# A hybrid two-layer trunk: another order of ring chunks, expert lists, first gathers and norm sums

**Profiler page.** The page is one execution under the profiler, slowest core; times in us unless marked ns, Lnnn a source line. Parts: engine busy times, 40 slices in busy tenths (PEclk is TensorE's granted clock), DMA queues, the critical chain, the costliest instruction groups (busy, mean ns, idle before and its releaser), DMA issues.

```text
span 1457.7 us, 21438 instructions
## 1 busy us (share of the span) xinstructions
PE 1289.8 (88%) x7908; PEld 822.3 (56%) x7908; DVE 609.1 (42%) x1507; ACT 394.9 (27%) x823; POOL 304.2 (21%) x291
## 2 busy tenths in 40 slices
PE   4879998989986999998859998999999679779986
PEld 2445577764455665555734675555564456445546
DVE  3996734563073231113530025888810732301126
ACT  4215113222040112221400123676610411112212
POOL 5001300000011233322527265000000032223330
PEclk7989999798996899999979999999999769889999
DMA  8754314236197879977495634000001637989851
GB/s 229 228 173 62 78 58 145 87 123 195 58 303 322 328 289 337 341 261 260 56 149 184 193 125 161 14 1 2 1 30 58 231 100 278 385 333 324 296 207 58
DMA packets 129535, 257.36 MB, mean 177 GB/s; under 512 B 20183, under 2 KB 102475, under 8 KB 114444
## 3 DMA queue, kind: packets, MB, share of 16 engines
q1 hardware_dynamic: 98176, 188.76, 38.0%
q0 software_dynamic: 25296, 47.18, 12.5%
q10 hardware_dynamic: 5964, 20.07, 3.4%
HBM read 319.22 MB, written 22.55 MB: 234 GB/s over the span
## 4 chain that ended last, share of the span: by engine, by line
PE 68%; DVE 13%; DMA 7%; ACT 6%; issue 4%; POOL 1%; ACTq 1%; DVEq 0%; POOLq 0%
PE bank L887 15%; PE bank L558 10%; PE bank L758 8%; PE bank L905 7%; PE bank L544 4%; DMA arena<-in_e_w_up,arena 3%; ACT arena L1462 2%; PE bank L876 2%; PE bank L1071 2%; PE bank L701 2%; PE bank L1042 2%; DMA arena<-in_n_w_in 2%; PE bank L1054 2%; PE bank L956 1%; PE bank L778 1%
## 5 line engine op out<-in xcount | busy, mean ns | idle before, releaser
L887 PE MATMUL bank<-arena 128*64 x1024 | 240.5, 395 | 24.8 <-DMA arena<-in_e_w_up,arena 18.7
L889 PE MATMUL bank<-arena 128*64 128x256 f32 x1024 | 240.5, 395 | 0.0
L887 PEld LDWEIGHTS bank<-arena 128*64 128x64 f32 x1024 | 143.6, 143 | 106.6 <-issue 38.4
L558 PE MATMUL bank<-arena 128*128 128x512 f32 x320 | 140.1, 598 | 17.2 <-DMA arena<-in_n_w_in 17.2
L889 PEld LDWEIGHTS bank<-arena 128*64 128x64 f32 x1024 | 143.6, 143 | 0.0
L2081 DVE SCALAR_TENSOR_TENSOR arena<-bank,arena 128x256 f32<-128x256 f32 x32 | 15.5, 484 | 273.0 <-ACT arena L1375 272.8
L905 PE MATMUL bank<-arena 128*64 x256 | 115.3, 593 | 4.9 <-issue 4.9
L758 PE MATMUL bank<-arena 128*128 128x512 f32 x256 | 115.6, 608 | 0.8 <-ACT arena L1331 0.8
L907 PE MATMUL bank<-arena 128*64 128x512 f32 x256 | 115.3, 593 | 0.0
L558 PEld LDWEIGHTS bank<-arena 128*128 128x128 f32 x320 | 61.0, 192 | 93.2 <-issue 75.2
L2355 POOL MEMSET arena<- 128x4096 f32 x2 | 7.0, 3508 | 388.6 <-DVEq L1494 234.6
(11 more groups left out here) (490 smaller groups left out, 2322.0 us busy)
## 6 DMA issues: line engine op xcount, KB each, us to landing
arena<-in_ada_w SPq DMA_DIRECT2D x48, 1024.0 KB, 6.0
arena<-in_e_w_gate SPq DMA_DIRECT2D x32, 1024.0 KB, 5.1
arena<-in_e_w_up SPq DMA_DIRECT2D x32, 1024.0 KB, 7.1
arena<-in_e_w_down SPq DMA_DIRECT2D x32, 1024.0 KB, 8.4
expert_rows<-arena ACTq DMA_DIRECT2D x30, 512.0 KB, 7.7
arena<-in_a_w_in SPq DMA_DIRECT2D x10, 1024.0 KB, 9.6
arena<-in_n_w_in SPq DMA_DIRECT2D x10, 1024.0 KB, 6.2
arena<-in_a_w_out SPq DMA_DIRECT2D x4, 1024.0 KB, 7.0
```

Of the source, the lines that this page charges most:

```text
L558: last = mm(bank(stage, i)[:, :], chunk(kind, m, c)[:, k, j * P:(j + 1) * P], hT[:, k, :], start=(k == 0), stop=(k == KD - 1))
L887: mm(b[0:HS, CC * n:CC * n + CC], xgT[:, e % 2, k, 0:HS], w2[:, CC * k:CC * k + CC], start=(k == 0), stop=(k == KD - 1), skip_group_check= ...
L889: last = mm(b[HS:P, CC * n:CC * n + CC], xgT[:, e % 2, k, HS:P], chunk(w, l, e)[:, k, :], start=(k == 0), stop=(k == KD - 1), skip_group_c ...
```

**Starting point.**

| what | before |
|---|---|
| median of 3 runs (lowest to highest) | 1460.05 us (1459.51 to 1461.03) |
| the profiled execution's own time | 1459.43 us |
| its span | 1457.7 us |
| mean granted TensorE clock, as a share of full speed | 0.922 |
| TensorE matmul busy | 1289.8 us (88%) |
| VectorE busy | 609.1 us (42%) |
| ScalarE busy | 394.9 us (27%) |
| GpSimd busy | 304.2 us (21%) |
| chain that ended last: PE, DVE, DMA, ACT | 68%, 13%, 7%, 6% |

**Computes.**

```
mod = einsum(silu(c), ada_w) + ada_b            # shift, scale, gate of every norm
for layer in 0, 1:
    h = rmsnorm(x) * g * (1 + scale) + shift
    y = mlstm_s5_mixer(h)  if layer == 0 else  nsa_mixer(h)   # projections h @ w_in, ...
    x = x + gate * y
    h = rmsnorm(x) * g * (1 + scale) + shift
    # top-1 of 4 groups, top-2 of its 4 experts; 16 experts of hidden width 256
    y = sum over experts of  gate_e * (silu(h @ w_gate[e]) * (h @ w_up[e])) @ w_down[e]
    x = x + gate * y
out = rmsnorm(x) * final_g
```

**Patch.** It has four parts. The two key and value chunks of the compressed branch stand first in the order of layer 1's chunks. The lists of the experts from unit 2 on are made one at every second unit, two units ahead, where before they were made at every unit from the start until all were there. GpSimd gathers the rows of unit 0 before it waits for the second weights' index and gathers the first of them. The sums of squares behind the experts follow each tile's matmuls one tile behind, not two.

```diff
 for _e in range(NI2 + 1):
-    MOE_ORDER += [("gu", 0), ("i", 0)] * (_e == 0) + [("i", _e + 1)] * (_e + 1 < PAIRS)
+    MOE_ORDER += [("gu", 0)] * (_e == 0) + [("i", _e // 2)] * (_e % 2 == 0 and _e // 2 < PAIRS)
     MOE_ORDER += [(k, _e + 1) for k in ("x0", "x1") if _e + 1 < NI2] + [("ht", _e - 1)] * (_e > 0)
     MOE_ORDER += [("gu", _e)] * (0 < _e < NI2) + [(k, _e - 1) for k in ("y0", "y1") if _e]
...
-L1_CHUNKS = [("nin", 0, 4), ("ada", 3, 0), ("nin", 0, 5), ("ada", 3, 1), ("nin", 0, 0), ("ada", 3, 2), ("nin", 0, 1),
+L1_CHUNKS = [("nin", 0, 4), ("nin", 0, 5), ("ada", 3, 0), ("nin", 0, 0), ("ada", 3, 1), ("ada", 3, 2), ("nin", 0, 1),
              ("ada", 3, 3), ("ada", 3, 4), ("nin", 0, 2), ("ada", 3, 5), ("nin", 0, 3), ("cw", 0, 0), ("cw", 0, 1),
...
-                    if 2 <= t < NT + 2:
-                        st, u = f"norm{2 * l + 2}", t - 2
+                    if 1 <= t < NT + 1:
+                        st, u = f"norm{2 * l + 2}", t - 1
                         wait_bank(pe, st, u)
                         pe.wait_ge(S["sq_tile"], NT * l + u + 1)
...
+                rows(0)
                 pool.wait_ge(S["xa_ready"], l + 1)
                 second("eg", 0)
-                rows(0)
                 second("eu", 0)
                 rows(1)
```

**Effect.** The kernel now needs 0.68% less time.

The changed kernel took 1450.82 us (median of 4 executions, 1448.94 to 1454.21) beside 1460.54 us before (1459.51 to 1462.85). The ratio is 0.9932, with a 95% interval from 0.9911 to 0.9952: it is 9.9 us faster, with an interval of 7.0 to 13.0 us. The profiled execution was the slowest of the four (1454.21 us, span 1452.5 us), so the spans of the two profiles differ by 5.2 us only.

The account below looks back on a forecast made before the run. TensorE was taken to set the end nearly everywhere, except where it waits. The terms -5 (ring order), -5 and -3.5 (norm sums), +2 (lists), -0.5 (first rows) sum to -12 us: 1448 us, range 1441 to 1456.

Parts of the forecast that it names:

- The ring's order: Layer 1's query chunks: with the keys leading, the 17.2 us wait goes, new waits come; queries end about 5 us earlier.
- a new one came for the second chunk: Layer 1's queries: a new TensorE wait of about 8 us, numbered query chunk 1 in the prediction.
- the third chunk's wait: Layer 1's queries: a new 5 us wait for query chunk 2, whose slot GpSimd's ada sum frees.
- The norm sums in layer 0: Behind layer 0's experts: first sum about 3.6 us earlier, second no longer behind the last tile; 5 us less.
- The norm sums in layer 1: Behind layer 1's experts: sums one tile behind, about 3.5 us less.
- The lists: Experts of both layers: the same seven lists per layer, 1.88 us each, moved later; about +2 us.
- The step that they cost where they had been hidden in a wait: Experts: some lists ran inside three waits for gathered weights, 18.7 us in all; moved out they cost.
- Layer 1 was forecast with the wrong sign: Layer 1's experts: the same seven lists per layer, moved later, cost time; about +2 us for the lists in sum.
- lists that come just before their gathers delay them: Experts: lists arrive just before their gathers, which then start up to 1 us later.
- The first rows ahead: Unit 0's rows, gathered ahead of the second weights: about -0.5 us.

**Why the prediction held in sum and not in its parts.**

The kernel became 9.9 us faster, from 1460.54 to 1450.82 us, because of two of the four parts: the key chunks at the head of the ring and the sums of squares one tile earlier. With the ring's order alone the kernel took 1454.18 us and with the norm sums alone 1453.33 us, both beside 1460.77 us before; with both of them and nothing else it took 1445.57 us beside 1461.38 us. That is 5.7 us each and 15.3 us together. The other two parts brought nothing that could be measured or cost time. The stretches named below are read from eight profiles: before, after, each part alone, the ring's order with the norm sums, and everything but the moved first gather.

- *The ring's order, forecast at 5 us.* TensorE idled 17.2 us ahead of the first query chunk, whose slot was one of the keys'. That wait went, as forecast, and a new one came for the second chunk: 9.7 us, forecast at 8. For the third chunk 5 us were forecast and 0.4 us were found, because the second chunk, 9.7 us late and then 1.4 us slower than the first, put off the need for the third until just before it came (at 787.34 us, 5.2 us after GpSimd's sum of ada chunk 2 had freed its slot). The forecast added two waits of which one runs inside the other: in the three profiles with ring order and norm sums the third chunk's wait is 0.2 to 0.4 us, and with the ring's order alone there is none. From the first key matmul to the compression the four kernels with the new order take 98.9 to 99.5 us, the four with the old one 106.2 to 107.7 us: 7.4 us between the means. The mechanism was right, and the third chunk's wait, 5 us in the sum, was the term that was mis-sized.
- *The norm sums in layer 0, forecast at 5 us.* VectorE waited 4.03 us for the first sum, which TensorE ran behind the third tile's product; with the new order it waits 0.46 us. From unit 15's gate product to the keys the kernels take 42.4 to 44.0 us with it and 49.1 to 49.3 us without: 6.0 us between the means. The wait for the query chunk did not take it back: with the norm sums alone it is 17.9 us, and the chunk comes 49.2 us after the first key matmul, before 49.1 us. The biases' transfers, which run while that chunk is under way, start 7.5 us behind the same last residual in all eight profiles and moved with it.
- *The norm sums in layer 1, forecast at 3.5 us.* From unit 15 to the end it is 55.3 to 58.1 us with them and 56.7 to 59.4 us without: 1.4 us between the means, with ranges that overlap. The overlap comes from ahead of the sums: the first tile's residual itself starts 2.2 us sooner in some profiles than in others. Between the first and the last tile's residual it is 19.1 to 19.7 us with them and 22.3 to 23.7 without, 3.9 us between the means; from the last residual to the end 17.4 to 17.8 with them and 15.7 to 15.9 without, so 1.9 us are given back and 2.1 us are left. The trace after shows the giving back. ScalarE's last square root (L1195) stands in its program behind copies (L1205) of the first tile's transposes, and TensorE now makes these (L940) behind the last sum (L932):

```profile
1438.10 3.75 PE L932 MATMUL bank<-arena,ones 128*128 128x128 f32 x16 [4.55 <-ACT arena L1191]
...
1441.64 3.67 PE L940 MATMUL bank<-ident,arena 128*128 128x128 f32 x24
1442.74 0.60 ACT L1205 ACTIVATE arena<-bank 128x512 f32<-128x512 f32 x1 [4.59 <-PE bank L940]
...
1444.08 0.30 ACT L1195 ACTIVATE rstd<-rstd 128x128 f32<-128x128 f32 x1
...
1444.42 0.95 DVE L2125 RECIPROCAL rstd<-rstd 128x128 f32<-128x128 f32 x1 [2.24 <-ACT rstd L1195]
```

  and before:

```profile
1449.61 0.95 DVE L2125 RECIPROCAL rstd<-rstd 128x128 f32<-128x128 f32 x1 [0.43 <-ACT rstd L1195]
```

  VectorE waits 2.24 us for that root where it waited 0.43 us before, when the transposes of the first tile ran ahead of the last sum. The forecast had followed the sums and not what stood behind them in each engine's program.
- *The lists, forecast to cost 2 us.* With the lists alone moved the kernel took 1460.88 us beside 1460.77, 1.0 us more by the ratio with an interval from 0.4 us less to 2.6 us more; the forecast 2 us are neither shown nor excluded. The step that they cost where they had been hidden in a wait was right for layer 0: two lists had run beside the issue and the landing of unit 1's gathered weights, and the units took 206.8 to 207.6 us with the lists spread, beside 203.2 to 204.2 us in the kernels that changed neither them nor the first gather. Layer 1 was forecast with the wrong sign: there the units take 218.3 to 220.7 us with them and 220.7 to 225.5 us without, 3.6 us less between the means. In layer 1 unit 1 started 20.1 to 21.0 us after unit 0 instead of 22.4 to 24.7 us, since two lists fewer stand between them, which before had taken 3.54 and 3.55 us there instead of the 1.95 us of the others. Part of that was lost again: the forecast had lists that come just before their gathers delay them, and the waits for gathered rows are 20.0 to 21.5 us in the three kernels with the lists spread, 8.1 to 11.0 us in the other five. The waits for gathered weights moved to other units and hardly changed in sum (18.7 and 17.6 us).
- *The first rows ahead, forecast to give 0.5 us.* The wrong sign: alone they made the kernel 4.5 us slower by the ratio of 1.0031 (interval 1.0014 to 1.0047; medians 1463.67 and 1460.77 us). The gather could start no earlier, because VectorE's list was ready only then; it only took the place of the gathers of second weights, the last of which was issued 2.4 us later, and the first gate product, which needs them too, began 2.2 us later. The forecast looked at what the moved instruction would win and not at what it was put in front of.

By the stretches the parts come to 7.4 + 6.0 + 1.4 us gained, 2.2 us lost and about nothing for the lists (3.8 us more in layer 0, 3.6 us less in layer 1): 12.6 us, near the upper end of the measured 7.0 to 13.0 us and next to the forecast 12 us. The forecast 1448 us came near the time because what three terms turned out better by these stretches (the ring, the norm sums in layer 0, the lists) made up for what two turned out worse (the norm sums in layer 1, the first rows). That the sum fits so well is luck; that the ring and the norm sums in layer 0 carry the gain is not.

The second query chunk was first held up in SyncE's order: its slot was free at 734.88 us, but ada chunk 2 in front of it waited for the last key matmul, so it was issued at 744.77 us. Why it then took until 771.5 us, where such a chunk of 1 MB landed in 6.2 us in the median before, is seen in the DMA engines. The first query chunk of the kernel before went the same way: issued at 733.99 us, it landed at 761.58 us. Windows of the kernel with ring order and norm sums, whose biases are issued from 705.00 to 714.5 us (stretch, us, busy time of PE, PEld, DVE, ACT and POOL, granted clock, DMA share, GB/s):

```profile
712.00:725.00 13.00, 13.00 (x62) 11.45 (x61) 3.03 (x5) 0.00 (x0) 10.47 (x9) 1.00 1.06 105
...
735.00:750.00 15.00, 14.66 (x36) 6.00 (x32) 0.04 (x1) 1.50 (x3) 0.00 (x0) 1.00 1.10 118
750.00:759.00 9.00, 0.00 (x0) 0.00 (x0) 0.00 (x0) 0.30 (x1) 5.57 (x2) 0.63 1.08 305
759.00:775.00 16.00, 15.55 (x32) 6.64 (x32) 0.00 (x0) 0.66 (x2) 15.17 (x9) 0.89 0.58 183
```

The engines are full (a share above 1) at 105 to 118 GB/s until about 750 us, and then move 305 GB/s. The chunks on SyncE's queue share them with the biases on GpSimd's. In all eight profiles the late chunk's first matmul starts shortly behind the landing of the last bias: 0.8 to 1.2 us behind it in the four kernels with the old ring order, 6.9 to 7.1 us in the four with the new one. The Trainium skill's page "DMA: Bandwidth & Descriptors" (Queues, rings and completion order) says that each DMA engine goes in turn through the queues that have work for it; the trace agrees in so far as the chunks make headway while the biases run, at a rate far below their own (a chunk that lands 1.0 us behind the last bias, as before, has moved most of its 1 MB beside them), and no run here took the biases away, so how the engines share is not shown. That those transfers hold the chunk up is thus argued from the times of eight profiles and not shown by an experiment.

**What to carry to other kernels.**

When a wait is taken off a ring, follow the ring: the next chunk comes late that stands in the issue order behind one whose slot is not free yet (the second query chunk here), or whose own slot hangs on a slower consumer (the third), and here 10.1 of 17.2 us of waiting were left. Waits of the same engine that follow each other may overlap, so they are not simply added. An instruction moved ahead in an in-order program wins only the time that its place had cost it, and it delays all that it passes; look first at what releases it. Work that runs inside a wait is free, so moving it elsewhere has to be counted at its full price, as the two lists in layer 0 show (3.8 us).

**What the runs showed of the hardware.**

The time ahead of the routing, where nothing was changed, ran from 423.3 to 428.3 us over eight profiles, a spread that is half of the effect: one profile of each kernel does not measure a change of this size.

The DMA engines were full at 105 GB/s while the biases were loaded and at 305 GB/s right after. A full share is not a measure of bytes.

After 9.68 us of idle time TensorE began the second query chunk at a lower granted clock: that chunk took 15.43 us with the full change, and 15.55 us with ring order and norm sums alone, beside 14.00 us of the first. In the windows above, of the latter, the idle stretch shows 0.63 and the one with this chunk 0.89 of full speed, and 1.00 while it was busy before. So the wait cost more than its idle time, here 1.4 to 1.6 us. The Trainium skill's page "TensorE: Matmul & The Clock Gate" (What's actually happening) names two levels, 1.2 and 2.4 GHz; a mean of 0.89 over a stretch is in keeping with time at both.
